# The two sigmoid gates of an attention and pooling decoder step as seven products of block sums instead of eight products of blocks

## The chip, the cores and the metric

The kernel runs on one core of one Trainium2 chip. The metric is the device time of the whole program in microseconds. Three runs of the kernel before gave 2081.78, 2081.12 and 2080.75 us, a median of 2081.12 us.

## The reference

One layer of a decoder trunk runs for 512 prompt tokens and 8 sample tokens, each 2048 wide, all in float32. One input projection feeds everything, attention and a pooling mixer follow, and the two branches are merged by gates:

```python
z = h @ w_in      # parts: q, k, v, qi, ki, wi, ga, u, gb, ma, mb
a  = (attn * silu(ga)) @ w_a_proj
bb = (pool * silu(gb)) @ w_b_proj
m  = sigmoid(ma) * a + sigmoid(mb) * bb
y  = x + gate * (m @ w_out)             # then a final RMSNorm
```

`ma` and `mb` are 2048 columns each, `pool` is 1024 wide, everything else in these lines is 2048 wide. The sample tokens choose the best 256 of their 2049 past positions (a top-k in rounds of 8) and attend to gathered rows of a paged cache.

## The kernel before

All 520 tokens (`TOK`) lie along the free axis, as two halves of 260 (`HALF`). The model width lies on the partitions in 16 slices (`KT`). Activations stand in SBUF as a rounded high part and a remainder (`act_hi`, `act_lo`). A weight tile is 128 columns of a matrix by all of its rows, 1 MB, and goes through four engines: SP loads it into `raw[p]` (line 308), ScalarE rounds it to `whi[p]` (`hi`, line 566), GpSimd takes the remainder `wlo[p]` in four subtractions of 128x512 (`lo`, line 465), and TensorE runs `tile` (line 1373): for each of 16 slices three products (high by high, high by low, low by high), each for both token halves, so 96 matmuls of 128x128 by 260. With `w_b_proj` there are 8 slices and 48 matmuls. `p` alternates between two sets of buffers, so the loading, rounding and splitting of one tile lie under the matmuls of the other. The order on each engine is the order in which its code is written, and semaphores join the engines.

The stages are numbered by the counts `Q_A` to `Q_G`. Those that matter here:

- D (from `Q_D`): four groups, each with two tiles of `u`, the pooling windows on VectorE, two tiles of `gb` and the small product with `w_pool` (line 1618). VectorE turns a gate into 1/(1+exp(-x)) (lines 1147 to 1154). One wait of PE between groups is for VectorE.
- E: 16 times a tile of `mb` and a half tile of `w_b_proj`. ScalarE takes the exponential, VectorE the reciprocal (line 1169) and one round of the sample top-k (lines 1165 to 1171). The products of both stay in SBUF (`big2`).
- F1: 16 tiles of `ma`. Between quarters of the tiles PE does the attention of the samples, GpSimd issues the gathers of the cache (line 533), four of them after a tile.
- F2: 16 tiles of `w_a_proj`. They need the attention rows, which come back from DRAM through `att_stage` and are rounded by ScalarE (lines 749, 750) and split by VectorE (lines 1196, 1197). Between quarters PE computes the adaLN gate in small products of 32 columns (line 1700).
- G: `w_out` in four chunks of 512 columns (line 1763). For each of 16 slices, four row tiles with three products each, and the samples with two products (`sm`, 128 columns wide, of which 16 hold something).

```python
for kk in range(4): ...
    trio = ((sm[:, k, :], wh), (sm[:, k, :], wl))
```

## Time and profile before

| | |
|---|---|
| median of 3 runs | 2081.12 us |
| the profiled execution | 2081.37 us |
| its span, first to last instruction | 2079.6 us |
| TensorE (PE) busy | 2009.0 us, 97% |
| VectorE (DVE) busy | 1140.8 us, 55% |
| GpSimd (POOL) busy | 863.1 us, 42% |
| ScalarE (ACT) busy | 494.9 us, 24% |
| mean granted TensorE clock | 0.988 |

Busy shares are of the span. They are means over stages that differ, so the stage tables in the rows below are what to read for any one stage. Beside the span about 1.8 us of the execution lie outside the first and last instruction.

### The profile page before, as it was taken

What the parts mean: (1) busy time and instruction counts of PE and PEld (TensorE: products, weight loads), DVE (VectorE), ACT (ScalarE), POOL (GpSimd) and SP (SyncE); (2) the same over time, 40 slices, a digit from 0 to 9 for tenths busy, and PEclk for the clock granted to TensorE, in tenths of its full rate; (3) what the DMA queues carried; (4) which work ended last, traced back from release to release, by engine and by line L of the source; (5) the groups of instructions that cost most, each with busy time, mean ns of one, the idle gap of its engine ahead of it and who ended that gap; (6) DMA issues with size and microseconds to landing.
All of it is one profiled execution on the core that took longest, in us unless ns stands there. A gap on an engine that the chain in (4) does not pass through costs nothing.

```text
span 2079.6 us, 35794 instructions
## 1 busy us (share of the span) xinstructions
PE 2009.0 (97%) x15122; PEld 1835.9 (88%) x15138; DVE 1140.8 (55%) x1510; ACT 494.9 (24%) x621; POOL 863.1 (42%) x700
## 2 busy tenths in 40 slices
PE   4789999999999999999999999999999999999997
PEld 1379999898999999999999999999999999887776
DVE  2246666576777777775556666667544611142223
ACT  3222222343222222221111211111122311132112
POOL 0044444554343443434444444444565443344441
PEclk9789999999999999999999999999999999999999
DMA  9953223444323323233333233334666564643222
GB/s 340 355 166 86 70 74 81 146 139 119 95 71 91 84 72 91 71 91 110 82 85 90 62 91 91 91 91 111 154 211 203 163 203 147 195 133 136 81 91 115
DMA packets 325060, 258.70 MB, mean 124 GB/s; under 512 B 6587, under 2 KB 275063, under 8 KB 323655
## 3 DMA queue, kind: packets, MB, share of 16 engines
q1 hardware_dynamic: 312943, 228.10, 37.4%
q0 software_dynamic: 5120, 16.77, 2.4%
q10 hardware_dynamic: 6912, 12.59, 1.9%
q8 instruction: 67, 1.10, 0.2%
q14 instruction: 18, 0.15, 0.0%
HBM read 246.43 MB, written 11.48 MB: 124 GB/s over the span
## 4 chain that ended last, share of the span: by engine, by line
PE 89%; DMA 4%; DVE 2%; ACT 1%; issue 1%; SPq 1%; POOL 1%; ACTq 0%; POOLq 0%; DVEq 0%
PE acc L1373 68%; PE ps L1763 9%; DMA ring<-in_w_ada 4%; PE ps L1569 2%; PE ps L1559 2%; PE ps L1443 1%; PE acc L1763 1%; PE ps L1549 1%; DVE big L1217 1%; PE ps L1700 1%; ACT whi L566 1%; PE ps L1481 1%; PE ps L1618 1%; PE acc L1387 1%; POOL wlo L465 1%
## 5 line engine op out<-in xcount | busy, mean ns | idle before, releaser
L465 POOL TENSOR_TENSOR wlo<-raw,whi 128x512 fp32r<-128x512 f32 (+1 forms) x616 | 789.3, 1312 | 1016.0 <-ACT whi L566 1016.0
L1373 PE MATMUL acc<-act_hi,whi 128*128 128x260 f32 x3904 | 810.4, 289 | 5.3 <-POOL wlo L465 2.9
L1373 PE MATMUL acc<-act_hi,wlo 128*128 128x260 f32 x3904 | 786.5, 283 | 0.0
L1373 PE MATMUL acc<-act_lo,whi 128*128 128x260 f32 x3904 | 784.8, 283 | 0.0
L1373 PEld LDWEIGHTS acc<-act_hi,whi 128*128 128x128 f32 x3904 | 604.2, 189 | 42.6 <-issue 37.0
L1373 PEld LDWEIGHTS acc<-act_hi,wlo 128*128 128x128 f32 x3904 | 601.7, 189 | 0.0
L1373 PEld LDWEIGHTS acc<-act_lo,whi 128*128 128x128 f32 x3904 | 601.5, 188 | 0.0
L566 ACT CAST whi<-raw 128x2048 fp32r<-128x2048 f32 (+1 forms) x154 | 280.8, 1824 | 1056.8 <-PE acc L1373 891.1
L1763 PE MATMUL ps<-whi,act_hi 128*128 128x512 f32 x256 | 101.3, 396 | 0.0
L1763 PE MATMUL ps<-whi,act_lo 128*128 128x512 f32 x256 | 101.2, 395 | 0.0
L1763 PE MATMUL ps<-wlo,act_hi 128*128 128x512 f32 x256 | 100.9, 394 | 0.0
L1260 DVE TENSOR_TENSOR big<-acc,big 128x520 f32<-128x520 f32 x16 | 11.2, 698 | 155.6 <-PE acc L1373 155.6
L1387 PE MATMUL acc<-ring,cWide 128*32 128x512 f32 x256 | 49.1, 862 | 37.5 <-DMA ring<-in_w_ada 34.9
L939 DVE TENSOR_TENSOR qiT<-acc,cosT 128x520 f32<-128x520 f32 x32 | 22.4, 699 | 107.9 <-PE acc L1373 107.9
L1387 PEld LDWEIGHTS acc<-ring,cWide 128*32 128x32 f32 x256 | 6.1, 125 | 68.2 <-DMA ring<-in_w_ada 64.1
L699 ACT ACTIVATE accS<-ps,misc 128x128 f32<-128x128 f32 (+1 forms) x64 | 32.9, 526 | 128.7 <-DVE misc L1083 128.7
L1167 DVE TENSOR_SCALAR e_back<-e_back 128x520 f32<-128x520 f32 x16 | 17.9, 1116 | 80.2 <-ACT e_back L737 80.2
L502 POOL COPY vcur<-vtok 128x512 f32 (+1 forms) x16 | 9.7, 609 | 123.1 <-PE ps L1559 111.7
L1763 PEld LDWEIGHTS ps<-whi,act_hi 128*128 128x128 f32 x256 | 48.0, 188 | 13.7 <-issue 2.4
L963 DVE SCALAR_TENSOR_TENSOR accS<-reluP,misc,accS 128x256 f32<-128x256 f32 (+2 forms) x48 | 58.9, 1278 | 0.4 <-ACT reluP L640 0.4
L1763 PEld LDWEIGHTS ps<-wlo,act_hi 128*128 128x128 f32 x256 | 48.1, 188 | 11.4
L1763 PEld LDWEIGHTS ps<-whi,act_lo 128*128 128x128 f32 x256 | 48.0, 187 | 11.5
(276 smaller groups left out, 2131.3 us busy)
## 6 DMA issues: line engine op xcount, KB each, us to landing
raw<-in_w_in SPq DMA_DIRECT2D x106, 1024.0 KB, 5.7
ring<-in_w_ada SPq DMA_DIRECT2D x32, 1024.0 KB, 14.2
raw<-in_w_a_proj SPq DMA_DIRECT2D x16, 1024.0 KB, 6.9
gate_unit<-in_w_ada SPq DMA_DIRECT2D x16, 1024.0 KB, 5.6
raw<-in_w_out SPq DMA_DIRECT2D x16, 1024.0 KB, 5.0
raw<-in_w_b_proj SPq DMA_DIRECT2D x16, 512.0 KB, 4.6
x_tok<-in_x_prompt SPq DMA_DIRECT2D x4, 1024.0 KB, 16.5
att_dram<-silu_ga ACTq DMA_DIRECT2D x16, 256.0 KB, 3.8
```

The costliest lines, as they stand in the source:

```text
L465: return nc.gpsimd.tensor_tensor(wlo[p][:, a:b], raw[p][:, a:b], whi[p][:, a:b].bitcast(F32), ALU.subtract)
L566: nc.scalar.copy(whi[p][:, 0:n], raw[p][:, 0:n]).then_inc(hi_ready[p], 1)
L699: last = nc.scalar.activation(prob[:, OFF[b]:OFF[b] + w], ps[:, bank, c:c + w], ACT.Exp, bias=nmq[:, b:b + 1], scale=ATT_SCALE, accum_out= ...
L939: v.tensor_tensor(halves(dst), accv[p], halves(cosT[:]), ALU.mult)
L963: last = v.scalar_tensor_tensor(a, reluP[:, OFF[b]:OFF[b] + (b + 1) * P], wiq[:, bass.ds((b - 1) * HEADS + h, 1)], a, ALU.mult, ALU.add)
L1217: v.reciprocal(big1[:, n - 1, :], e_back[:]).then_inc(S("sma_ready"), 1)
L1373: last = mm(acc[p][:, a, 0:HALF], w, x[:, k, a * HALF:(a + 1) * HALF], start=(k == 0 and n == 0), stop=(k == kt - 1 and n == 2))
L1387: last = mm(acc[c % 2][32 * k:32 * k + 32, 0, :], cWide[:, 4 * (u % 4) + k, :], ring[RING_AT[u]][:, k * 512:(k + 1) * 512], start=(u % 4 = ...
L1443: last = mm(ps[:, b - 1, 0:(b + 1) * P], qiT[p][:, b * P:(b + 1) * P], kiT[:, 0:(b + 1) * P], start=True, stop=True)
L1559: last = mm(ps[:, 3, kb * P:512], vcur[:, kb, :], probT[:, n * P:(n + 4 - kb) * P], start=(kb == 0), stop=(kb == 3))
L1569: last = mm(o, qT[:, b * P:(b + 1) * P], kT[:].rearrange("p k n -> p (k n)")[:, bass.ds((h // 4) * TOK, (b + 1) * P)] if not isinstance(h, ...
L1763: last = mm(o, x, w, start=(k == 0 and n == 0), stop=(k == KT - 1 and n == len(trio) - 1))
```

## The change

The columns of `mb` and `ma` are taken in 16 pairs of tiles (`PAIRS`, `mb` first). The matrix of a pair is cut in four blocks, two halves of the rows by two tiles of 128 columns, and the activations in four blocks, two halves of the slices by two halves of the tokens. Eight products of blocks become seven products of sums of blocks (Winograd's form). A product (`block`) has 8 slices and one token half: 24 matmuls of 260 columns, so a pair has 168 matmuls where two tiles had 192.

- Three sums of activation blocks are made once, on GpSimd in stage D (`token_sums`, `token_low`), the last by VectorE in the first pair.
- Weight blocks 0 to 3 of 512 KB stand once each in the two `raw` buffers (`load_block`). Four of the seven weight operands are sums, made by VectorE (`block_sum`, 128x1024) into `wsum`, which is the same memory as `wlo`. ScalarE rounds every operand (`pair_high`, 128x1024), GpSimd takes its remainder in two subtractions of 128x512 (`pair_low`, 14 in a pair). Products 0, 5 and 6 use blocks 0, 1 and 3 as they are. High and low parts have four slots for seven products (`SLOT`).
- VectorE adds the products to four quarters of the pair (`quarter`, seven times, 128x260), ScalarE takes one exponential of 128x1040, VectorE adds 1, and SP stores the result to DRAM (`keep_gates`). The gates of `ma` come back in two loads, those of `mb` one by one (`load_mb`), and the reciprocals are taken then.
- `w_b_proj` is moved behind `w_a_proj` (stage X), the pooled rows wait in DRAM. `w_pool` is loaded in two parts. Eight rounds of the sample top-k move to stage D (`top_round(HEADS + j)`), eight to the first eight pairs.
- In `w_out` the samples of four slices are computed side by side in four groups of 32 output columns of the array, in plain float32 from `raw`, without the split, and summed after.
- Most new semaphores are old ones that count on (`since`, `counts`).

```diff
+PAIRS = 16
+SLOT = (0, 1, 2, 3, 0, 1, 3)
+PLAIN = {0: 0, 5: 1, 6: 3}
+SUMS = {1: 1, 2: 2, 3: 3, 4: 4}
...
+    tok_sum = [at(f"tok_sum{n}", A2 + 16640 * n + 8320, [P, 8, HALF]) for n in range(3)]
...
+    wsum = [at(f"wsum{p}", 99328 + 8192 * p, [P, 2048]) for p in range(2)]
...
+    sm = at("sm", Z, [P, KT, 32])
...
+    def block_of(b):
+        return raw[b // 2][:, 1024 * (b % 2):1024 * (b % 2) + 1024]
+    def slot_hi(i):
+        return whi[SLOT[i] // 2][:, 1024 * (SLOT[i] % 2):1024 * (SLOT[i] % 2) + 1024]
+    def slot_lo(i):
+        return wlo[SLOT[i] // 2][:, 1024 * (SLOT[i] % 2):1024 * (SLOT[i] % 2) + 1024]
+    def slot_sum(i):
+        return wsum[SLOT[i] // 2][:, 1024 * (SLOT[i] % 2):1024 * (SLOT[i] % 2) + 1024]
...
+        def load_block(g, b):
+            c = (C_MB if g < 8 else C_MA) + 256 * (g % 8) + P * (b // 2)
+            sp.dma_start(block_of(b).rearrange("p (k n) -> p k n", n=P),
+                         w_in[1024 * (b % 2):1024 * (b % 2) + 1024, c:c + P].rearrange("(k p) n -> p k n", p=P)
+                         ).then_inc(counts(f"block_landed{b}"), 16)
...
+                sp.wait_ge(lo_ready[0], Q_W)
+                load_block(0, 0)
+                load_block(0, 1)
+                sp.wait_ge(lo_ready[1], Q_W)
+                load_block(0, 2)
+                load_block(0, 3)
...
+        def keep_gates(g):
+            sp.wait_ge(*since("gate_one", g + 1))
+            sp.dma_start(one_dram[2 * g:2 * g + 2].rearrange("t p n -> p t n"), cbuf[g % 2][:]
+                         ).then_inc(counts(f"gate_kept{g % 2}"), 16)
+        def load_att(n):
+            k = (n + 8) % KT
+            if n >= STAGES:
+                sp.wait_ge(S("att_split"), n - STAGES + 1)
+            sp.dma_start(att_stage[n % STAGES][:], att_dram[k]).then_inc(stage_landed[n % STAGES], 16)
+        for g in range(PAIRS):
+            if g:
+                keep_gates(g - 1)
+            if g + 1 < PAIRS:
+                sp.wait_ge(*since("sum_ready", 4 * g + 4))
+                sp.wait_ge(*since("pair_lo", 7 * g + 1))
+                load_block(g + 1, 0)
+                load_block(g + 1, 2)
+                sp.wait_ge(*since("pair_lo", 7 * g + 6))
+                load_block(g + 1, 1)
+                sp.wait_ge(*since("pair_lo", 7 * g + 7))
+                load_block(g + 1, 3)
+        sp.wait_ge(*since("sum_ready", 4 * PAIRS))
+        sp.wait_ge(*since("pair_lo", 7 * PAIRS - 1))
+        load(Q_W, 0, cols(w_a, 0), first=True)
...
+        def load_mb(j):
+            if j >= 2:
+                sp.wait_ge(S("m_ready"), j - 1)
+            sp.dma_start(mb_back[j % 2][:], one_dram[j]).then_inc(counts(f"mb_landed{j % 2}"), 16)
...
+        def token_sums(k):
+            t1, t2, t3 = (tok_sum[n][:, k:k + 2, :] for n in range(3))
+            u1, u3 = (tok_part[n][:, k:k + 2, :] for n in (0, 2))
+            minus(t1, token_part(act_hi, k, RIGHT), token_part(act_hi, k, LEFT))
+            minus(u1, token_part(act_lo, k, RIGHT), token_part(act_lo, k, LEFT))
+            minus(t3, token_part(act_hi, k + 8, RIGHT), token_part(act_hi, k, RIGHT))
+            pool_chain.step(minus(u3, token_part(act_lo, k + 8, RIGHT), token_part(act_lo, k, RIGHT)))
+            plus(t3, t3, u3)
+            pool_chain.step(plus(t1, t1, u1))
+            pool_chain.step(minus(t2, token_part(act_hi, k + 8, RIGHT), t1))
+            plus(t2, t2, token_part(act_lo, k + 8, RIGHT)).then_inc(S("token_summed"), 1)
...
+        for m in range(1, 8):
+            lo(Q_D + m, 0)
+            if m <= 4:
+                token_sums(2 * m - 2)
+            lo(Q_D + m, 1)
+            if m >= 4:
+                token_low(2 * m - 8)
+        def pair_low(g, i):
+            pool.wait_ge(*since("pair_hi", 7 * g + i + 1))
+            if i in (1, 2):
+                pool.wait_ge(*since("sum_ready", 4 * g + i + 1))
+            source = block_of(PLAIN[i]) if i in PLAIN else slot_sum(i)
+            minus(slot_lo(i)[:, 0:512], source[:, 0:512], slot_hi(i)[:, 0:512].bitcast(F32))
+            minus(slot_lo(i)[:, 512:1024], source[:, 512:1024], slot_hi(i)[:, 512:1024].bitcast(F32)
+                  ).then_inc(S("pair_lo"), 1)
...
+        for g in range(PAIRS):
+            for i in range(7):
+                pair_low(g, i)
+                if g >= 8 and i in (4, 6):
+                    sample_rows(2 * (g - 8) + (i == 6))
...
+        def pair_high(g, i):
+            if i in PLAIN:
+                b = PLAIN[i]
+                act.wait_ge(*since(f"block_landed{b}", 16 * (g + 1)))
+                if i:
+                    act.wait_ge(*since("prod_done", 7 * g + i - 3 + (i == 6)))
+                elif g:
+                    act.wait_ge(*since("prod_done", 7 * g - 2))
+                else:
+                    act.wait_ge(unit_done[0], Q_W)
+                source = block_of(b)
+            else:
+                act.wait_ge(*since("sum_ready", 4 * g + SUMS[i]))
+                source = slot_sum(i)
+            nc.scalar.copy(slot_hi(i), source).then_inc(counts("pair_hi"), 1)
...
+        for g in range(PAIRS):
+            n, c = 2 * (g - 8), cbuf[g % 2]
+            pair_high(g, 2)
+            pair_high(g, 3)
+            sample_exp(n)
+            if g:
+                gate_exps(g - 1)
+            if g >= 2:
+                act.wait_ge(*since(f"gate_kept{g % 2}", 16 * (g // 2)))
+            snap(g, 0, c[:, 0, LEFT])
+            pair_high(g, 4)
+            if g:
+                act.wait_ge(*since("quarter_done", 7 * g - 2))
+            snap(g, 1, pbuf[:])
+            pair_high(g, 5)
+            if g == 0:
+                act.wait_ge(*since("last_sum", 1))
+                nc.scalar.copy(last_hi, last_sum[:, 0:8, RIGHT]).then_inc(counts("last_hi"), 1)
+            sample_keys(n)
+            if n == 2:
+                first_rows()
+            sample_exp(n + 1)
+            pair_high(g, 6)
+            if g + 1 < PAIRS:
+                pair_high(g + 1, 0)
+                pair_high(g + 1, 1)
...
+        def top_round(n):
+            a = scoreS[:, 0:PAST + 1]
+            step(v.max(max8[0:NB], a))
+            step(v.max_index(idx8[:], max8[0:NB], a))
+            v.tensor_copy(idxS[:, 8 * n:8 * n + 8], idx8[:])
+            step(v.match_replace(a, max8[0:NB], a, TAKEN))
...
+                top_round(HEADS + j)
...
+        def block_sum(g, i, a, b, free):
+            if free is not None:
+                dve.wait_ge(*free)
+            v.tensor_tensor(slot_sum(i), a, b, ALU.add if i == 1 else ALU.subtract
+                            ).then_inc(counts("sum_ready"), 1)
+        def landed(g, *blocks):
+            for b in blocks:
+                dve.wait_ge(*since(f"block_landed{b}", 16 * (g + 1)))
+        def first_sums(g):
+            landed(g, 2, 3)
+            block_sum(g, 1, block_of(2), block_of(3), since("prod_done", 7 * g - 1) if g else (unit_done[0], Q_W))
+            landed(g, 0)
+            dve.wait_ge(*since("sum_ready", 4 * g + 1))
+            block_sum(g, 2, slot_sum(1), block_of(0),
+                      since("prod_done", 7 * g - 4) if g else (unit_done[1], Q_W))
...
+            block_sum(g, 3, block_of(1), slot_sum(2), since("prod_done", 7 * g) if g else None)
+        def fourth_sum(g):
+            block_sum(g, 4, block_of(0), block_of(2), since("prod_done", 7 * g + 1))
...
+        def quarter(g, i, dst, a, b, former):
+            if i is not None:
+                dve.wait_ge(*since("prod_done", 7 * g + i + 1))
+            if former:
+                dve.wait_ge(*since("quarter_done", 7 * g + former))
+            v.tensor_tensor(dst, a, b, ALU.add).then_inc(counts("quarter_done"), 1)
...
+        first_sums(0)
+        for g in range(PAIRS):
+            n, c = 2 * (g - 8), cbuf[g % 2]
+            third_sum(g)
+            if g:
+                after_fourth(g - 1, cbuf[(g - 1) % 2])
+            sample_att(n - 1)
+            sample_prob(n)
+            fourth_sum(g)
+            if g:
+                add_one(g - 1)
+            else:
+                dve.wait_ge(unit_done[1], Q_W)
+                dve.wait_ge(S("token_low"), 4)
+                last_block_sums()
+            sample_pages(n)
+            sample_pst(n)
+            sample_out(n)
+            after_sixth(g, c)
+            if 0 < g < 8:
+                top_round(24 + g)
+            sample_prob(n + 1)
+            after_third(g, c)
+            sample_att(n)
+            if g == 0:
+                last_block_low()
+            sample_pages(n + 1)
+            sample_pst(n + 1)
+            after_seventh(g, c)
+            if g + 1 < PAIRS:
+                first_sums(g + 1)
+            sample_out(n + 1)
+            after_second(g, c)
+            if g == 0:
+                top_round(24)
...
+        def block(g, i):
+            x_hi, x_lo = (
+                (act_hi[:, 0:8, LEFT], act_lo[:, 0:8, LEFT]), (tok_hi[0], tok_lo[0]), (tok_hi[1], tok_lo[1]),
+                (act_hi[:, 8:16, RIGHT], act_lo[:, 8:16, RIGHT]), (tok_hi[2], tok_lo[2]),
+                (act_hi[:, 8:16, LEFT], act_lo[:, 8:16, LEFT]), (last_hi, last_lo))[i]
+            pe.wait_ge(*since("pair_lo", 7 * g + i + 1))
+            for k in range(8):
+                wh, wl = slot_hi(i)[:, k * P:(k + 1) * P], slot_lo(i)[:, k * P:(k + 1) * P]
+                for n, (w, x) in enumerate(((wh, x_hi), (wh, x_lo), (wl, x_hi))):
+                    last = mm(banks[i], w, x[:, k, :], start=(k == 0 and n == 0), stop=(k == 7 and n == 2))
+            last.then_inc(counts("prod_done"), 1)
...
+                    if i == 4:
+                        last = mm(acc[0][32 * kk:32 * kk + 32, 0, :], sm[:, k, :], raw[p][:, kk * 512:(kk + 1) * 512],
+                                  start=(kq == 0), stop=(kq == 3))
+                        continue```

Three places of the order of instructions. First the queue of SP. Before, between the load of the page table and stage F1, one loop loads a tile of `w_in` and one of `w_b_proj` (the loop's bookkeeping is in the rows):

```order
L390 DMA pti<-in_page_table 8x16
L391 UNCONDITIONAL_BRANCH
L308 ISA [waits lo_ready0]
L308 DMA raw_52<-in_w_in 128x16x128
L308 ISA [waits lo_ready1]
L308 DMA raw_53<-in_w_b_proj 128x8x128
```

In the changed kernel the same place holds this, where `raw_52` has blocks 0 and 1, `raw_53` blocks 2 and 3, and `idx_acc` counts `gate_one`:

```order
L459 DMA pti<-in_page_table 8x16
L434 DMA raw_52<-in_w_in 128x8x128 [waits pair_lo,H_ready]
L434 DMA raw_53<-in_w_in 128x8x128
L434 DMA raw_52<-in_w_in 128x8x128 [waits pair_lo]
L434 DMA raw_53<-in_w_in 128x8x128 [waits pair_lo]
L464 DMA one_dram<-cbuf_139 128x2x520 [waits idx_acc]
```

A load used to wait for the remainder of the tile two before it. Now the last load of a pair, block 3, waits for the seventh remainder of the pair before. Next VectorE from the last gate of stage D. Before:

```order
L1154 SCALAR_TENSOR_TENSOR s_back<-ps,misc,e_back 128x520 [waits mix_mm,acc_free1]
L1158 TENSOR_TENSOR pool_lo<-s_back,pool_hi 128x520 [waits pg_ready,pool_hi_ready]
```

In the changed kernel (`x_landed0` to `x_landed3` count the landings of the blocks, `H_ready` the sums):

```order
L1415 SCALAR_TENSOR_TENSOR s_back<-ps,misc,e_back 128x520 [waits mix_mm,acc_free1]
L1362 MAX misc<-scoreS 8x8
L1363 MAX_INDEX idx_157<-misc,scoreS 8x8 [waits dve_chain]
L1364 COPY idxS<-idx_157 8x8 [waits dve_chain]
L1365 MATCH_REPLACE scoreS<-misc,scoreS 8x2049
L1448 TENSOR_TENSOR wsum_137<-raw_53 128x1024 [waits x_landed3,x_landed2,unit_done0,out_pool,dve_chain]
L1448 TENSOR_TENSOR wsum_138<-wsum_137,raw_52 128x1024 [waits unit_done1,H_ready,x_landed0]
L1448 TENSOR_TENSOR wsum_138<-raw_52,wsum_138 128x1024 [waits H_ready,x_landed1]
```

The first sums of the first pair stand behind a round of the top-k, and the first sum needs block 3. Last, GpSimd in a pair; the four rows for products 1 and 2:

```order
L635 TENSOR_TENSOR wlo_56<-wsum_137,whi_54 128x512 [waits H_ready,act_hi_ready]
L635 TENSOR_TENSOR wlo_56<-wsum_137,whi_54 128x512
L635 TENSOR_TENSOR wlo_57<-wsum_138,whi_55 128x512 [waits H_ready,act_hi_ready]
L635 TENSOR_TENSOR wlo_57<-wsum_138,whi_55 128x512
L635 TENSOR_TENSOR wlo_57<-wsum_138,whi_55 128x512 [waits act_hi_ready]
```

Before, a tile had four such subtractions behind one wait (`hi_ready`). Product 1 waits for the second sum and product 2 for the third, since a remainder overwrites the sum that it is taken from.

## Rows read from the trace of the kernel before

**Rows 1.** Windows by stage: us, busy us (count) of PE, PEld, DVE, ACT, POOL; clock; DMA.

```profile
1158.40:1435.00 276.60, 276.60 (x2306) 276.53 (x2304) 190.32 (x143) 55.85 (x49) 126.39 (x127) 1.00 0.35 89
1435.00:1644.00 209.00, 206.84 (x1820) 198.93 (x1819) 111.91 (x155) 52.26 (x73) 117.00 (x98) 1.00 0.59 175
```

**Rows 2.** Windows of the tile matmuls (line 1373) alone: PE and PEld busy.

```profile
1158.37:1434.97 276.60, 276.60 (x2304) 276.56 (x2304) 1.00 0.35 89
1508.04:1608.29 100.25, 85.71 (x672) 81.80 (x672) 1.00 0.66 209
1644.07:1657.58 13.51, 12.05 (x98) 11.63 (x97) 1.00 0.64 197
```

**Rows 3.** Waits in 1158.4 to 1644: who, for whom, total us, times, longest.

```profile
POOL wlo L465 <- ACT whi L566: 236.8, 33, 10.0
...
PE acc L1373 <- POOL wlo L465: 1.7, 1, 1.7
```

**Rows 4.** Timeline of POOL: start, length, what.

```profile
1611.53 5.21 POOL L465 TENSOR_TENSOR wlo<-raw,whi 128x512 fp32r<-128x512 f32 x4 [5.83 <-ACT whi L566]
...
1516.89 1.01 POOL L533 DMA_INDIRECT ksel<-in_cache_k,rowT  x1 [0.15 <-issue]
1518.20 1.00 POOL L533 DMA_INDIRECT ksel<-in_cache_k,rowT  x1 [0.30 <-issue]
```

**Rows 5.** Issues of DMA: count, KB, median us to landing; then one on SP's timeline.

```profile
raw<-in_w_in SPq DMA_DIRECT2D x106, 1024.0 KB, 5.7
raw<-in_w_b_proj SPq DMA_DIRECT2D x16, 512.0 KB, 4.6
att_dram<-silu_ga ACTq DMA_DIRECT2D x16, 256.0 KB, 3.8
...
1616.77 0.38 SPq L308 DMA_DIRECT2D raw<-in_w_a_proj  x1
```

**Rows 6.** Groups of DVE and ACT by form: busy us, mean ns.

```profile
L1174 DVE TENSOR_TENSOR big<-acc,s_back 128x520 f32 x16 | 11.2, 700 | 5.1 <-DVE scoreS L1171 5.1
L1169 DVE RECIPROCAL s_back<-e_back 128x520 f32<-128x520 f32 x16 | 54.4, 3402 | 0.6
...
L749 ACT CAST act_hi<-att_stage 128x512 fp32r<-128x512 f32 x16 | 9.9, 620 | 4.2 <-DMA att_stage<-att_dram 3.4 <-PE acc L1373 0.7
L566 ACT CAST whi<-raw 128x1024 fp32r<-128x1024 f32 x15 | 15.8, 1050 | 50.9 <-PE acc L1373 50.9
L566 ACT CAST whi<-raw 128x2048 fp32r<-128x2048 f32 x139 | 265.1, 1907 | 1005.9 <-PE acc L1373 840.2 <-PE ps L1763 103.5 <-PE acc L1763 41.4
```

**Rows 7.** Timeline of DVE and POOL where both read SBUF.

```profile
184.49 1.67 DVE L944 TENSOR_TENSOR qiT<-qiT,swp 128x520 f32<-128x520 f32 x1
185.57 1.74 POOL L465 TENSOR_TENSOR wlo<-raw,whi 128x512 fp32r<-128x512 f32 x1
...
1856.06 6.79 POOL L465 TENSOR_TENSOR wlo<-raw,whi 128x512 fp32r<-128x512 f32 x4 [5.56 <-ACT whi L566]
```

**Rows 8.** Timeline of DVE from the end of stage D into stage E.

```profile
1162.28 0.76 DVE L1154 SCALAR_TENSOR_TENSOR s_back<-ps,misc,e_back 128x520 f32<-128x520 f32 x1
...
1164.35 2.28 DVE L1165 MAX8 misc<-scoreS 8x8 f32<-8x2049 f32 x1
...
1179.64 2.27 DVE L1171 MATCH_REPLACE8 scoreS<-misc,scoreS 8x2049 f32<-8x2049 f32 x1
```

**Rows 9.** Windows of `w_out`'s matmuls (line 1763), then PE's timeline around one adaLN product.

```profile
1853.80:2067.90 214.10, 209.54 (x896) 167.61 (x896) 1.00 0.30 103
...
1726.92 1.07 PE L1700 MATMUL ps<-gate_unit,gate_wide 128*32 128x512 f32 x8
1727.91 0.51 PE L1373 MATMUL acc<-act_hi,whi 128*128 128x260 f32 x2
```

**Rows 10.** Windows early in the program: us, busy of PE, PEld, DVE, ACT, POOL; clock.

```profile
96.50:119.40 22.90, 14.65 (x64) 6.10 (x64) 5.23 (x13) 5.28 (x8) 5.48 (x4) 0.50 0.97 316
...
123.80:130.00 6.20, 6.20 (x54) 6.20 (x54) 6.20 (x7) 1.41 (x3) 3.79 (x3) 1.00 0.16 42
```

568 lines of the change are left out of this document (351 added, 217 removed), and 3 rows, old and new, of the table COUNTS_ON.

## The prediction

> **What bounds the kernel now.** I read the stage windows first. From 1158.4 to 1644 us, where both gates are computed, TensorE is busy for 276.6 of 276.6 and 206.84 of 209.0 us at the full clock [rows 1], VectorE for 69% of the first stretch and GpSimd for 46% and 56%. The waits say the same from the other side: ScalarE and GpSimd wait for TensorE, and TensorE waits for GpSimd once, 1.7 us [rows 3]. So the kernel is bound by the number of matmuls and their pace. The pace is read from stage E: 2304 matmuls of 260 columns in 276.6 us, 0.12 us each [rows 2]. A tile of 96 takes 11.52 us, a pair of tiles 23.04.
>
> By count alone the change saves 24 matmuls in each of 16 pairs, 384 x 0.12 = 46 us. The question is whether the operands of the seven products come as fast as 168 x 0.12 = 20.16 us a pair. Before, GpSimd gave a tile its remainders in 5.21 us [rows 4], 10.4 us a pair, and had half its time free. Now it makes 14 subtractions of 128x512 in a pair, at 5.21 / 4 = 1.303 us: 18.2 us.
>
> **The loop through block 3.** This is the step that decides. The first sum of a pair reads blocks 2 and 3. Block 3 has one place, it is the operand of product 6 of the pair before, and SP loads its successor only after the seventh remainder. So each pair closes a ring:
>
> - the seventh remainder ends, SP issues: 0.03 us (1611.53 + 5.21 = 1616.74 on GpSimd, 1616.77 on SP) [rows 4, 5];
> - 512 KB land: 4.6 us, the row of `w_b_proj`, which has the same shape. The bounds are 3.8 (256 KB) and 5.7 (1 MB) [rows 5]. I take 4.6, since block 1 is issued 2.6 us earlier on the same queue. With 0.1 us to VectorE: 4.7;
> - sums 1 and 2, one after the other, as the remainder of product 1 overwrites what sum 2 reads. A VectorE operation of 520 takes 0.70 us [rows 6]; 504 elements more at 0.96 a ns make 1.23, 1.17 from start to start. Two with their handoffs: 2.45 us. The rounding of product 1 (1.05 us [rows 6]) lies under the second;
> - the remainders of products 1 to 6: 12 x 1.303 = 15.6 us. That of product 0 lies under the landing.
>
> That is 22.8 us, already 2.6 us above the matmuls, whatever TensorE does.
>
> **The price of two engines at one memory port.** A VectorE operation with two SBUF inputs that meets a running GpSimd operation waits for its end and then holds the next one up: 520 elements took 1.67 instead of 0.70 us, and GpSimd's subtraction 1.74 instead of 1.30 [rows 7], so 0.45 us lost to GpSimd. In the same way four subtractions took 6.79 instead of 5.21 us [rows 4, 7]. A sum of 1024 elements then costs GpSimd 0.45 + 0.52 = about 1.0 us. Sums 3 and 4 fall in its busy time (2.0), the two quarter sums of 260 from SBUF cost about 0.2 each, and the addition of 1 over 1040 elements 0.45. Together 2.85 us, between 0 (all in GpSimd's pauses) and 5.4 (the first two sums too, and 0.7 for the addition). I take 2.85, since GpSimd pauses only while it waits for the first sums. The ring is 25.65 us. The quarter sums that read PSUM cost nothing: such an operation took 0.70 us in stage E beside a busy GpSimd [rows 6]. The Trainium skill (GPSIMD Engine Reference, Specifications) says that GpSimd's SBUF interface is shared with VectorE, with contention from instructions with two SBUF inputs or in a two-port mode; by it and by the rows it is the same operations that pay, and the page has no price.
>
> A plain pair thus takes 25.65 us against 23.04 before, and TensorE stands idle for 5.5 us of it.
>
> **Both gates.** Times are from 1158.37, where `mb` starts.
>
> - Entry: the first sum stands behind the last gate of stage D (its last operation ends at 1162.28 + 0.76 = 1163.04) and a round of the top-k, three passes of 2.27 us and a copy, 7.0 us [rows 8]: 1170.1, so 11.7 us.
> - Pair 0: VectorE also makes 12 sums and 4 remainders of 520 for the last activation block, 0.6 to 1.7 us each with GpSimd at work, and ScalarE casts 2080 elements: about 6 us over a plain one. Pair 1: a round of 7.0 us stands before sum 3, which is needed 2.6 us after sum 2: 5 us over. Pairs 2 to 9: plain. Ten pairs: 256.5 + 11 = 267.5 us.
> - Pairs 10 to 14 hold the gathers, 32 in all. They start 1.31 us apart [rows 4]. With eight of them GpSimd has 18.2 + 10.5 + all four sums and the rest at the port 4.9 = 33.6 us of work in a pair and becomes the bound by itself. Pairs with 6, 8, 8, 8 and 2 gathers: 31 + 3 x 33.6 + 28.2 = 160 us. Before, a tile with sample work took 100.25 / 7 = 14.3 us [rows 2], 28.6 a pair.
> - Pair 15 from its first sum to the end of product 6: 2.45 + 15.6 + 2.85 and 4 us by which the products trail: 25 us.
>
> Sum 464.2 us. Before: 16 x 11.52 = 184.3 for `mb`, 209.0 for `ma` and its start [rows 1], 393.3. The change adds 70.9 us where a count of matmuls says minus 46.
>
> **The other parts.**
>
> - Stage D: 32 additions and subtractions of 520 and 12 more of the remainders on GpSimd, 44 x 1.3 = 57 us in a stage of 200 us. Each group of eight stands between the remainders of two tiles: 10.5 us where the second has 11.5 us less 1.9 for its rounding [rows 6]. Some of it will be late: 2 us (0 to 6). The eight rounds of the top-k fit into VectorE's gaps between groups.
> - First tile of `w_a_proj`: it took 13.51 us instead of 11.52 [rows 2]. After the last products ScalarE now has two halves of the weight (2.1), 16 slices of attention (9.9), one exponential (1.2) and the next weight (1.9), 15.1 us [rows 6], where most slices used to be rounded under the tile before. With the last slice's way 17.5 us: plus 4 (0 to 8).
> - `w_b_proj`: 768 matmuls as before, 92 us; in a half tile of 5.76 us VectorE has 3.4 + 0.7 + 0.7 [rows 6], GpSimd 2.9 + 1.3. Hidden, barely; if not, 0.5 us a tile.
> - Into `w_out`: rounding and remainder of its first weight, 1.9 + 5.2 us, now have a half tile of 5.76 us as cover and a remainder of 1.3 us ahead: plus 2 (0 to 4).
> - `w_out`: 128 matmuls at 209.54 / 896 = 0.234 us go, 29.9 us. Sixteen groups of four slices come, at 1.0 us for the same shape in the adaLN product (1726.92 to 1727.91) [rows 9] and 0.1 for the change of form: 17.6 us. Minus 12.3 (10 to 14).
>
> The sum: 70.9 + 2 + 4 + 2 - 12.3 = plus 66.6 us. On the profiled execution's own 2081.37 us, 0.25 above the median, that is 2148 us.
>
> **The rivals.**
>
> - No price at the port: the sums fall into pauses of GpSimd, the ring is 22.8 us and the pairs with gathers about 28.6. Ten pairs lose 28 us, the others 20, entry and end 8: 2092 us. For it: the first two sums do fall into GpSimd's one pause. Against: sums 3 and 4 follow them at once, when the pause is over.
> - Faster: TensorE stays the bound, because the remainders or the landing are quicker than these rows. Then 16 x 20.16 + 24.7 for the sample work (209.0 - 184.3) + 11.7 - 3 = 356 us, 37 less than before, and with the other parts 2040 us. The point from which it decides is a ring of about 22 us, where the gates cost what `w_out` gives back. It would take a landing of 3.8 us and no price at the port at once, and that is still 22.0.
> - The clock: TensorE now waits in every pair. The granted clock was 0.50 from 96.5 to 119.4 us, with TensorE busy for 14.65 of 22.9 us, and 1.00 when it was busy throughout [rows 10]. In a pair it would be busy for 79%. If products 1 to 3 run at the lower level of 1.2 GHz, 5.76 us each, product 3 ends after 17.3, its slot's rounding and the seventh remainder follow (1.05 + 2.6), then landing, sums and remainder 1 (4.7 + 2.45 + 2.6): 30.8 us a ring, 5 more in ten pairs: 2199 us. By the Trainium skill (TensorE: Matmul & The Clock Gate, HAM oscillation) a loop in which TensorE waits for a DMA each time round loses its clock each time round; by that rule this is the case to expect. Against it: a slower TensorE waits less, and the pauses are in two pieces of some 3.5 and 1.5 us.
> - The gates' gain is just used up and nothing changes: it needs a ring of 22 us as above.
>
> **How the numbers follow.** The ring with the port 0.62 (2148, its own range 2125 to 2170 by the bounds above), without the port 0.13 (2092), the clock 0.15 (2150 to 2199), TensorE bound 0.07 (2040), no change 0.03. Within 0.2%, 4 us, is what a measurement of this kernel can't tell from no change. Faster 0.08, same 0.03, slower 0.89. The range goes from 2092, which leaves 0.1 and a little below, to 2195.
>
> **What the changed profile would show.** TensorE's busy share between 1160 and 1620 us near 80% with two waits in each pair, before product 1 and before product 2, for GpSimd; seven remainders of 2.6 us and one pause of GpSimd of some 4 us, ended by VectorE; first sums that wait for the landing of `raw`; starts of pairs 25.6 us apart, then 33. VectorE's sums at 1.2 us in the pause and over 2 us outside it. The prediction is wrong if the pairs start 20 to 23 us apart, if block 3 lands before the last remainder's end plus 4 us, or if the granted clock falls below 0.95 in the pairs.

## The result

The changed kernel takes 2165.09 us (median of 4 runs, 2164.24 to 2167.22), the kernel before 2080.93 us (4 runs, 2079.76 to 2081.78). The ratio is 1.0407, with a 95% interval of 1.0393 to 1.0421: 84 us slower, where the prediction said 2148 us with a range of 2092 to 2195.

The stage windows of the changed kernel, to be held against [rows 1]: both gates, `w_a_proj`, `w_b_proj` with the way into `w_out`, and `w_out` with the tail. Columns as there.

```profile
1159.30:1619.70 460.40, 375.65 (x2972) 362.57 (x2970) 341.65 (x369) 149.26 (x185) 355.81 (x254) 0.92 0.44 128
1619.70:1851.80 232.10, 215.22 (x1674) 195.12 (x1673) 86.10 (x75) 46.09 (x59) 94.29 (x76) 0.95 0.64 196
1851.80:1948.10 96.30, 92.66 (x770) 92.28 (x768) 78.75 (x52) 29.33 (x33) 66.54 (x79) 0.99 0.46 133
1948.10:2165.40 217.30, 205.39 (x904) 147.08 (x904) 56.98 (x98) 48.62 (x64) 87.38 (x62) 0.97 0.33 117
```

TensorE was busy throughout the gates; now for 376 of 460 us (82%), and GpSimd for 77%. Stage by stage, from the starts and ends of TensorE's groups in the two profiled executions (before, `w_b_proj` ran between the tiles of `mb`; its 92.2 us are 768 products at 0.12 us, an estimate, and the gates are the rest of 485.7):

| | before, us | after, us | measured | predicted |
|---|---|---|---|---|
| up to the start of the gates | 1158.4 | 1159.3 | +0.9 | +2 |
| both gates | 393.5 | 460.4 | +66.9 | +70.9 |
| `w_a_proj`, all 16 tiles | 209.7 | 232.1 | +22.4 | +4 |
| `w_b_proj` | 92.2 | 93.0 | +0.8 | 0 |
| into `w_out` | | | +3.3 | +2 |
| `w_out` | 214.1 | 205.6 | -8.5 | -12.3 |
| sum | | | +85.8 | +66.6 |

The gates by the starts of the first sum: entry 11.8 us, pair 0 33.4, pair 1 30.3, pairs 2 to 7 148.6 (24.8 each), pair 8 30.6, pair 9 27.2, pairs 10 to 14 153.8, pair 15 to its last product 24.7; together 460.4.

**A plain pair** is one of pairs 2 to 7. GpSimd's timeline over pair 4 and into pair 5, which starts at 1308.07 (start, length, line, operation; a row may stand for several instructions in a row):

```profile
1286.44 12.40 POOL L635 TENSOR_TENSOR wlo<-wsum,whi 128x512 fp32r<-128x512 f32 x8 [4.72 <-DVE wsum L1448]
1298.81 2.54 POOL L635 TENSOR_TENSOR wlo<-raw,whi 128x512 fp32r<-128x512 f32 x2
1301.65 2.54 POOL L635 TENSOR_TENSOR wlo<-raw,whi 128x512 fp32r<-128x512 f32 x2 [0.31 <-ACT whi L923]
1304.53 2.53 POOL L635 TENSOR_TENSOR wlo<-raw,whi 128x512 fp32r<-128x512 f32 x2 [0.33 <-ACT whi L923]
```

and VectorE's over the start of the same pair:

```profile
1283.76 1.23 DVE L1448 TENSOR_TENSOR wsum<-raw 128x1024 f32<-128x1024 f32 x1 [1.40 <-issue]
1285.08 1.23 DVE L1448 TENSOR_TENSOR wsum<-wsum,raw 128x1024 f32<-128x1024 f32 x1
1286.55 2.25 DVE L1448 TENSOR_TENSOR wsum<-raw,wsum 128x1024 f32<-128x1024 f32 x1
1289.06 1.95 DVE L1448 TENSOR_TENSOR wsum<-raw,raw 128x1024 f32<-128x1024 f32 x1
```

The ring can be read off: first sum at 1283.76, first remainder 2.7 later, the seventh remainder ends at 1304.19, SP's timeline has the load of block 3 at 1304.23, and the next first sum starts 3.84 us after that. 24.3 us in all. But VectorE stood still for only 0.37 us before that sum (from 0.32 to 1.77 us before those of pairs 3 to 8, 0.8 on average), so a second chain, through VectorE's own work, lies right behind the ring; experiment 1 shows it. In the pause of GpSimd a sum takes 1.23 us; the third and fourth, beside it, 2.25 and 1.95, and eight of its subtractions take 12.40 instead of 8 x 1.25 = 10.0. The waits of pair 5 (engine, tile and line; what it waited for; us, times, longest) show TensorE behind GpSimd once (in pairs 2 and 3 twice), and GpSimd behind the sums:

```profile
POOL wlo L635 <- DVE wsum L1448: 3.7, 1, 3.7
PE acc L2063 <- POOL wlo L635: 2.5, 1, 2.5
```

The clock falls inside a pair. Windows of pair 4 (engines as above, then granted clock, DMA share, GB/s): TensorE's wait, and the stretch of products 1 and 2 at one half:

```profile
1286.60:1290.00 3.40, 0.01 (x1) 0.00 (x0) 3.40 (x4) 1.95 (x3) 3.40 (x3) 1.00 0.01 2
1291.60:1295.00 3.40, 3.40 (x18) 3.40 (x17) 1.12 (x1) 1.01 (x3) 3.40 (x3) 0.50 0.40 135
```

**The first tiles of `w_a_proj`.** Windows with the busy time of TensorE and of its weight loads, granted clock, DMA share and GB/s: first tile, second and third.

```profile
1625.90:1645.90 20.00, 15.87 (x96) 15.69 (x97) 0.74 0.92 324
1645.90:1664.40 18.50, 11.75 (x99) 11.57 (x97) 0.89 0.86 265
1664.40:1678.70 14.30, 14.30 (x97) 14.30 (x98) 0.79 0.96 294
```

The second tile's products are done in some 12 us and then TensorE stands for 6.75 us; the third takes 14.3 us, at a granted clock of 0.79. The waits of 1619 to 1665 and SP's queue say why:

```profile
POOL wlo L582 <- ACT whi L752: 28.2, 2, 21.8
ACT whi L752 <- DMA raw<-in_w_a_proj: 20.5, 2, 17.7
PE acc L1741 <- DVE act_lo L1441: 10.1, 2, 6.0
PE acc L1741 <- POOL wlo L582: 6.8, 1, 6.8
```

```profile
1632.30 0.44 SPq L464 DMA_DIRECT2D one_dram<-cbuf  x1
1640.36 0.38 SPq L503 DMA_DIRECT2D big<-one_dram  x1
1640.78 0.58 SPq L506 DMA_DIRECT2D pool_raw<-pool_dram  x1
1641.41 3.62 SPq L363 DMA_DIRECT2D raw<-in_w_a_proj  x1
```

The load of the third tile is issued at 1641.41, behind the store of the last gates (1632.30), the wait of 8 us for that store, and two loads of 2 MB that use the same DMA engines (324 and 265 GB/s in the first two tiles). ScalarE stands for 17.7 us until its weight is there.

### The profile page after: what moved, and what is told of

It reads as the page before. It is cut to its first block and busy times, and to the rows that moved or that the text cites. A ratio compares the mean times of both kernels' runs of the same rounds, so it can differ in the third digit from the quotient of the medians.

```text
span 2165.4 us, 35272 instructions
## 1 busy us (share of the span) xinstructions
PE 1992.7 (92%) x14738; PEld 1801.7 (83%) x14754; DVE 1334.6 (62%) x1662; ACT 565.2 (26%) x730; POOL 1109.3 (51%) x864
## 5 line engine op out<-in xcount | busy, mean ns | idle before, releaser
L582 POOL TENSOR_TENSOR wlo<-raw,whi 128x512 fp32r<-128x512 f32 (+1 forms) x488 | 619.5, 1300 | 753.4 <-ACT whi L752 732.2
L1741 PE MATMUL acc<-act_hi,whi 128*128 128x260 f32 x2880 | 604.7, 291 | 19.7 <-DVE act_lo L1441 10.1
L1741 PE MATMUL acc<-act_hi,wlo 128*128 128x260 f32 x2880 | 582.4, 284 | 0.0
L1741 PE MATMUL acc<-act_lo,whi 128*128 128x260 f32 x2880 | 581.6, 284 | 0.0
L1741 PEld LDWEIGHTS acc<-act_hi,whi 128*128 128x128 f32 x2880 | 449.3, 190 | 53.7 <-issue 45.7
L1741 PEld LDWEIGHTS acc<-act_lo,whi 128*128 128x128 f32 x2880 | 446.9, 190 | 0.0
L1741 PEld LDWEIGHTS acc<-act_hi,wlo 128*128 128x128 f32 x2880 | 446.4, 190 | 0.0
L752 ACT CAST whi<-raw 128x2048 fp32r<-128x2048 f32 (+1 forms) x121 | 217.2, 1795 | 862.8 <-PE acc L1741 622.2
L635 POOL TENSOR_TENSOR wlo<-wsum,whi 128x512 fp32r<-128x512 f32 x128 | 200.7, 1602 | 90.2 <-DVE wsum L1448 90.2
L2063 PE MATMUL acc<-tok_hi,whi 128*128 128x260 f32 x384 | 117.6, 306 | 52.7 <-POOL wlo L635 52.7
L2063 PE MATMUL acc<-act_hi,whi 128*128 128x260 f32 x512 | 151.3, 296 | 12.2 <-DVE act_lo L1518 6.0
L2063 PE MATMUL acc<-act_lo,whi 128*128 128x260 f32 x512 | 149.1, 291 | 0.0
L2063 PE MATMUL acc<-act_hi,wlo 128*128 128x260 f32 x512 | 148.6, 290 | 0.0
L635 POOL TENSOR_TENSOR wlo<-raw,whi 128x512 fp32r<-128x512 f32 x96 | 125.8, 1335 | 12.7 <-ACT whi L923 12.4
L2063 PEld LDWEIGHTS acc<-tok_hi,whi 128*128 128x128 f32 x384 | 79.5, 207 | 57.2 <-DVE cbuf L1483 28.8
L2063 PE MATMUL acc<-tok_lo,whi 128*128 128x260 f32 x384 | 115.2, 300 | 0.0
L2063 PE MATMUL acc<-tok_hi,wlo 128*128 128x260 f32 x384 | 115.1, 300 | 0.0
L2063 PEld LDWEIGHTS acc<-act_hi,whi 128*128 128x128 f32 x512 | 100.8, 197 | 15.4 <-DVE cbuf L1483 8.4
L923 ACT CAST whi<-wsum 128x1024 fp32r<-128x1024 f32 x64 | 67.2, 1050 | 163.5 <-DVE wsum L1448 156.0
## 6 DMA issues: line engine op xcount, KB each, us to landing
raw<-in_w_in SPq DMA_DIRECT2D x74, 1024.0 KB, 5.7
ring<-in_w_ada SPq DMA_DIRECT2D x32, 1024.0 KB, 14.3
raw<-in_w_in SPq DMA_DIRECT2D x64, 512.0 KB
raw<-in_w_a_proj SPq DMA_DIRECT2D x16, 1024.0 KB, 8.4
gate_unit<-in_w_ada SPq DMA_DIRECT2D x16, 1024.0 KB, 5.2
raw<-in_w_out SPq DMA_DIRECT2D x16, 1024.0 KB, 5.2
raw<-in_w_b_proj SPq DMA_DIRECT2D x16, 512.0 KB, 4.1
```

The lines of the kernel that those rows point to most:

```text
L582: return nc.gpsimd.tensor_tensor(wlo[p][:, a:b], raw[p][:, a:b], whi[p][:, a:b].bitcast(F32), ALU.subtract)
L635: return nc.gpsimd.tensor_tensor(out, a, b, ALU.subtract)
L752: nc.scalar.copy(whi[p][:, 0:n], raw[p][:, 0:n]).then_inc(hi_ready[p], 1)
L923: nc.scalar.copy(slot_hi(i), source).then_inc(counts("pair_hi"), 1)
L1741: last = mm(acc[p][:, a, 0:HALF], w, x[:, k, a * HALF:(a + 1) * HALF], start=(n_k == 0 and n == 0), stop=(n_k == kt - 1 and n == 2))
L2063: last = mm(banks[i], w, x[:, k, :], start=(k == 0 and n == 0), stop=(k == 7 and n == 2))
```

## The experiments

Twelve kernels, each timed beside runs of the kernel before (2080.1, 2080.75 and 2080.76 us in the three groups). Differences below are between medians, against the changed kernel's 2165.1 where nothing else is said.

**1. A second place for block 3.**

```diff
-    def block_of(b):
+    def block_of(b, g=0):
+        if b == 3 and g % 2:
+            return spare[:]
...
                 load_block(g + 1, 2)
+                load_block(g + 1, 3)
...
-                sp.wait_ge(*since("pair_lo", 7 * g + 7))
-                load_block(g + 1, 3)
```

> The changed kernel, with a second place for block 3 in the odd pairs, so that it is loaded together with blocks 0 and 2 and no longer waits for the seventh remainder. Ring theory (the loop through block 3 sets the pace of a plain pair): the landing of 4.7 us leaves the loop, GpSimd's own 18.2 us of remainders and what it loses at the memory port become the bound, so plain pairs go from 24.4 to 22 to 23.2 us and the kernel becomes 10 to 20 us faster than the changed one (2145 to 2155). Rival, TensorE is the bound once the landing is away: plain pairs of 20.2 to 20.8 us, over 35 us faster (2125 or less). Rival, the pace is set by something else (the clock or GpSimd alone): plain pairs stay at 24.4, no change (2165).

Measured 2154.92 us (2153.09 to 2157.37), 10.2 less. Pairs 3 to 7 last 119.4 / 5 = 23.9 us instead of 124.6 / 5 = 24.9. The landing was on the path, but taking it away gives only 1 us a pair: the next loop is nearly as long. VectorE's timeline at the end of a pair of this kernel shows it. VectorE waits for product 2, and from then on it never stands still: a quarter sum, a round of the top-k (7.2 us, of which the last pass is shown), four more quarter sums, and the first sum:

```profile
1296.31 0.43 DVE L1484 TENSOR_TENSOR cbuf<-acc,cbuf 128x260 f32<-128x260 f32 x1 [4.97 <-PE acc L2064]
1301.58 2.27 DVE L1366 MATCH_REPLACE8 scoreS<-misc,scoreS 8x2049 f32<-8x2049 f32 x1
1303.88 0.96 DVE L1484 TENSOR_TENSOR cbuf<-acc,cbuf 128x260 f32<-128x260 f32 x2
1304.76 1.55 DVE L1484 TENSOR_TENSOR cbuf<-pbuf,cbuf 128x260 f32<-128x260 f32 x2
1306.23 1.21 DVE L1449 TENSOR_TENSOR wsum<-raw,spare 128x1024 f32<-128x1024 f32 x1
```

The loop runs from sum 1 over the remainder of product 1 to the start of that product (6.3 us), over products 1 and 2 to VectorE (7.6 us), and through VectorE's queue back to sum 1 (9.9 us): 23.9 us. The round of the top-k stands in it. No kernel here takes the round out of these pairs. The first sum waits for product 5 too, which starts at about 1301.8 and at 0.12 us a matmul ends near 1304.7, an estimate; so without the round a pair would be at most some 1.5 us shorter.

**2. TensorE's pause filled.**

```diff
+            if g < 8:
+                for r in range(22):
+                    mm(ps[:, 0, 0:HALF], act_hi[:, 0, 0:P], act_hi[:, 1, LEFT], start=(r == 0), stop=(r == 21))
             block(g, 1)
```

> The changed kernel with 22 extra products of 260 columns (discarded results) in TensorE's pause before product 1 of pairs 0 to 7. Clock theory (the granted clock falls to one half in nearly every pair after this pause, and the slow product 1 lengthens the pair): with the pause filled the clock stays at 1.0, product 1 takes 2.8 instead of 3.9 us, pairs 0 to 7 shorten by 1 us or more each, 8 us or more in all (2157 or less). Ring theory (product 1 is hidden behind the loop through block 3): the clock rises, the pairs stay at 24.4 us and the time within 3 us of the changed kernel (2162 to 2168).

Measured 2167.57 us (2161.85 to 2168.94): no gain. The windows of pairs 3 to 7, of the changed kernel and of this one (all engines, then granted clock, DMA share, GB/s):

```profile
1258.90:1383.50 124.60, 108.92 (x841) 107.85 (x840) 93.42 (x91) 43.99 (x50) 99.85 (x70) 0.93 0.39 107
```

```profile
1257.10:1378.40 121.30, 116.26 (x952) 114.43 (x951) 93.71 (x91) 44.17 (x50) 99.98 (x70) 1.00 0.40 109
```

The clock comes back to 1.00 and the five pairs shorten by 3.3 us in all, to 24.3 each. So the lower clock costs 0.7 us a pair on average here, not 5, and what it gave back was gone again by the end of the gates, in pairs 9 to 14 (the first sum of pair 8 came 5.1 us earlier than in the changed kernel, that of pair 15 0.8 us).

**3. Both together**, with 16 extra products instead of 22.

> The kernel with a second place for block 3 (2154.9), with 16 extra products of 260 columns in TensorE's pause before product 1 of pairs 0 to 7. There the plain pairs still lasted 23.9 us, with product 1 at 3.9 to 4.5 us instead of 2.9. Clock theory (with block 3 out of the way the loop goes through sums 1 and 2, the remainder of product 1, products 1 to 5 and back to the first sum, so the slow product 1 is on it): with the pause filled pairs 1 to 7 shorten by 1.0 to 1.5 us, 6 to 10 us in all (2145 to 2149). Rival, GpSimd with the port, or VectorE's round of the top-k before the last quarters, sets 23.9: no change (2153 to 2157), though the clock is at 1.0.

Measured 2155.89 us (2153.83 to 2157.52), the same as with block 3 alone. Pairs 3 to 7 are 117.8 / 5 = 23.6 us, so product 1's pace is worth 0.3 of them: product 1 is over sooner, and TensorE then waits 0.9 us for the remainder of product 2, which needs the third sum. The clock theory in its strong form fell twice. The time agrees with the rival on record, by which VectorE's round of the top-k or GpSimd sets the pace.

**4 and 5. Two more VectorE additions in pairs 1 to 7**, with both inputs in SBUF, and as a twin with one in PSUM (`ps[:, 0:2, :]` in place of the first).

```diff
+                if g < 8:
+                    for _ in range(2):
+                        step(v.tensor_tensor(spare[:]..., act_hi[:, 2:4, 0:512].bitcast(F32),
+                                             act_hi[:, 0:2, 0:512].bitcast(F32), ALU.add))
```

> The changed kernel with two more VectorE additions of 128x1024 in each of pairs 1 to 7, whose result is thrown away; both inputs in SBUF. Port theory (a VectorE operation with two SBUF inputs that meets a running GpSimd operation holds GpSimd up, 0.95 to 1.0 us for 1024 elements): 2 us more for each of these pairs in the loop through block 3, 14 us slower than the changed kernel in all (2179), less where one falls into GpSimd's pause. Rival, VectorE has free time in a pair and only its own queue counts: 0 to 4 us, and the same as in the twin with one input in PSUM.

> The twin of the kernel before it in this list: the same two VectorE additions of 128x1024 in pairs 1 to 7, but one of the inputs in PSUM. Port theory: no loss at the port, within 3 us of the changed kernel (2162 to 2168), and at least 8 us faster than the twin. Rival, VectorE's queue counts: as slow as the twin. The additions last 1.1 to 1.2 us here and about 2.2 in the twin where GpSimd works.

Measured 2177.04 us (2173.51 to 2179.96) and 2169.09 us (2166.11 to 2171.46): 12 and 4 more, 8 between the twins. The extra operation itself, in the view of its tile (min/median/max ns), first with SBUF inputs, then with PSUM:

```profile
L1580 DVE TENSOR_TENSOR spare<-act_hi x14: 2182/2251/2300, 1220.5 to 1379.6; 128x1024 f32<-128x1024 f32 x14
```

```profile
L1580 DVE TENSOR_TENSOR spare<-ps,act_hi x14: 1210/1218/1225, 1222.1 to 1372.0; 128x1024 f32<-128x1024 f32 x14
```

And GpSimd's eight subtractions beside them, in the same order:

```profile
1292.45 14.33 POOL L636 TENSOR_TENSOR wlo<-wsum,whi 128x512 fp32r<-128x512 f32 x8 [5.22 <-DVE wsum L1449]
```

```profile
1290.37 12.40 POOL L636 TENSOR_TENSOR wlo<-wsum,whi 128x512 fp32r<-128x512 f32 x8 [5.03 <-DVE wsum L1449]
```

14.33 against 12.40: 0.97 us of GpSimd's time for each addition of 1024 elements from SBUF, nothing for one that reads PSUM. The prediction had estimated 1.0. Pairs 1 to 7 last 8.7 us longer than in the twin, 1.2 us each rather than 1.9, since GpSimd's two short pauses of 0.3 us disappear first.

**6. One subtraction of 1024 instead of two of 512.**

```diff
-            minus(slot_lo(i)[:, 0:512], ...)
-            minus(slot_lo(i)[:, 512:1024], ...).then_inc(S("pair_lo"), 1)
+            minus(slot_lo(i), source, slot_hi(i).bitcast(F32)).then_inc(S("pair_lo"), 1)
```

> The changed kernel with each remainder of a product in one GpSimd subtraction of 128x1024 instead of two of 128x512. If the second instruction costs a start of its own of 0.05 to 0.2 us, six remainders in the loop give back 0.3 to 1.2 us a pair, 4 to 15 us in all (2150 to 2161). Rival, the port: VectorE's sums that meet a remainder now wait up to 2.5 us for its end instead of 1.3, which takes back the gain or more: 2163 to 2175.

Measured 2166.17 us (2162.84 to 2168.86): no change, as the rival said. A remainder takes 2.40 us instead of 2.51, but sum 3 now waits for a longer instruction (3.3 us in the median, 2.2 in the changed kernel):

```profile
L635 POOL TENSOR_TENSOR wlo<-wsum,whi x64: 2340/2404/3406, 1173.6 to 1608.2; 128x1024 fp32r<-128x1024 f32 x64
L1446 DVE TENSOR_TENSOR wsum<-raw,wsum x16: 1225/3309/3347, 1173.6 to 1599.2; 128x1024 f32<-128x1024 f32 x16
```

Up to pair 9 this kernel was 4.6 us ahead (its first sums of pairs 1 and 9 lie 204.9 us apart, not 209.5), at the end of the gates level.

**7. The two loads of 2 MB behind the third and fourth tile of `w_a_proj`.**

```diff
         for n in range(2, 2 * 8):
             load(Q_W + n // 2, n % 2, cols(w_a, P * n))
+            if n == 3:
+                late_loads()        # big2[:, 8:16] and pool_raw, moved from above
```

> The changed kernel, with the two loads of 2 MB (the stored gates of ma and the pooled rows) moved on SP's queue behind the loads of the first w_a tiles. Queue theory (the third tile of w_a waits because its load stands behind 4 MB of others): ScalarE's wait of 17.7 us for it shortens to under 8, the third tile starts some 8 to 15 us earlier, the clock keeps its full pace there, and the kernel is 7 to 18 us faster than the changed one (2147 to 2158). Rival, the 22.4 us of the stage come from ScalarE's chain of attention slices (the second tile waits for them as well): under 4 us faster. Rival, the loads come too late for VectorE's products of the gates: the wait moves into the first tiles' outputs, no gain.

Measured 2157.87 us (2157.58 to 2158.51), 7.2 less. From the first to the third tile it is 31.2 us, not 38.5, and the third takes 11.4, not 14.3. Of the stage's 22.4 us these 10 were the queue's; the gates of this profiled execution happened to be 3 us longer. The first tile is still 19.6 us.

**8. Also the order within the first tile.**

```diff
         for n in range(8): att_high(n)
+        act.wait_ge(*since("prod_done", 7 * PAIRS))
         hi(Q_W, 1, first=True)
         for n in range(8, KT): att_high(n)
+        gate_exps(PAIRS - 1)        # was after the third slice; add_one on VectorE likewise
```

> The kernel with the late loads of 2 MB (2157.9), and in the first tile of w_a_proj the rest put in order as well: all 16 attention slices are rounded and split before the last exponential and the last addition of 1, and the first half of the stored gates is loaded behind the attention rows. Theory (of the 19.6 us of the first tile, ScalarE's wait of 3.6 us for the last gate, its exponential of 1.1 and its wait of 2.2 for the staged rows are on the chain): the first tile shortens by 4 to 7 us, the kernel to 2151 to 2154. Rival, VectorE's splits (0.84 us a slice, and 2.7 where GpSimd works) are the chain by themselves: under 2 us.

Beyond the lines shown, SP also loads the first half of the stored gates behind the attention rows, and the store of the last gates moves to the late loads. Measured 2155.07 us (2151.33 to 2157.35), 2.8 less than experiment 7 (2157.58 to 2158.51); the runs do not overlap, if only by 0.2 us. The profile is clearer. Windows of the first three tiles:

```profile
1629.50:1645.20 15.70, 14.29 (x97) 13.88 (x97) 0.84 1.01 330
1645.20:1656.70 11.50, 11.50 (x98) 11.50 (x97) 1.00 0.77 218
1656.70:1668.30 11.60, 11.60 (x99) 11.60 (x98) 1.00 1.07 378
```

The first tile is 4 us shorter. ScalarE's waits for the last gate (3.6 us) and for the staged rows (2.4 us) are gone. Which of the moves did it is not separated.

**9. Two rounds of the top-k moved, out of the entry and out of the end of pair 0.**

```diff
-                top_round(HEADS + j)
+                if j < 7:
+                    top_round(HEADS + j)
...
+            if g in (1, 2):
+                top_round(21 + 2 * g)
             after_sixth(g, c)
+            if g in (1, 2):
+                top_round(22 + 2 * g)
```

> The changed kernel with two rounds of the sample top-k moved: the one at the end of the stage of gb and u, and the one in pair 0, both into pairs 1 and 2, as second rounds. By the terms of the prediction the entry shortens by 7 us (11.8 to under 5) and pairs 0 and 1 by up to 5 us, 8 to 12 us faster (2153 to 2157). Rival, the two rounds come back in pairs 1 and 2, since VectorE has no 7 us free there: 0 to 4 us faster.

Measured 2157.91 us (2153.05 to 2162.83), 7.2 less. The entry is 4.6 us instead of 11.8 and pair 1 25.8 instead of 30.3; pairs 2 and 3 take 25.9 and 26.5 instead of 24.1 and 24.9. So the terms for the entry and for pair 1 were right (the round written at the end of pair 0 stands before the third sum of pair 1). Pair 0 stays at 33.4 us, as its surplus has nothing to do with the top-k.

**10. The gathers taken off GpSimd** (the rows fetched are the first of the cache and not the chosen ones, so the attention of the samples is of other rows).

```diff
-                if g >= 8 and i in (4, 6):
-                    sample_rows(2 * (g - 8) + (i == 6))
...
+            fetch_rows(n)          # ScalarE issues two plain loads of 128 rows for each, same waits
```

> The changed kernel with the 32 gathers of the sample rows taken off GpSimd: ScalarE issues plain loads of as many rows of the cache instead, at about the same places. The rows are not the chosen ones, so the attention of the samples is of other rows. GpSimd theory (in pairs 10 to 14 GpSimd with eight gathers of 1.3 us each is the bound): the periods of 31 to 34 us fall to 24.4 to 26, the kernel becomes 25 to 40 us faster than the changed one (2125 to 2140). Rival, the chain of the sample attention through TensorE, VectorE and ScalarE sets these pairs: they stay at 30 us or more, under 12 us faster.

Measured 2167.87 us (2164.93 to 2169.49): no gain. Pairs 10 to 14 take 152.9 us, 153.8 in the changed kernel. GpSimd is busy for 20 of 32 us there instead of 27, and has new waits. The waits of 1450 to 1595 us:

```profile
POOL wlo L635 <- ACT whi L921: 31.3, 9, 5.4
PE ps L2050 <- DVE oS L1567: 14.3, 3, 6.0
ACT whi L921 <- issue: 11.0, 4, 5.4
```

ScalarE now stands in front of its own DMAs, up to 5.4 us, and GpSimd waits 31 us for its roundings. The kernel removed one load and made new waits, so it does not say that GpSimd's gathers cost nothing. It says that they are not the only thing of that length there. The changed kernel's own waits in the same window:

```profile
PE ps L2017 <- DVE pS L1530: 11.8, 3, 4.1
```

TensorE waits 4 us in each of three pairs for the scaling of the samples' probabilities, an operation of 128x256 that took 0.35 us before. What it meets is told in the last section. It does not set the length of these pairs by itself: in experiment 7's kernel, where only one of the eight scalings took 5 us, pairs 10 to 14 lasted 156.4 us.

**11. Experiments 1, 8 and 9 together.**

> The changed kernel with the second place for block 3, with the order of the first w_a_proj tile of the kernel before last in this list, and with the two rounds of the top-k moved, all together. If they are apart in time and add up: 10 + 12 + 10 us faster than the changed kernel, 2133 (2128 to 2140), still over 50 us slower than the kernel before. Rival, each gives back what the others gained, in the pairs with gathers: over 2143. It would be below 2081 only if TensorE became the bound in the plain pairs, and their pace with block 3 apart was 23.4 us against 20.2.

Measured 2132.44 us (2131.81 to 2135.25), 32.7 less, where the three apart gave 10.2, 10.0 and 7.2. They add up, with 5 us on top whose cause no run separates, and the kernel is still 52 us slower than the one before (ratio 1.0253, 1.0236 to 1.0270).

**12. The kernel before, with only the samples of `w_out` changed.**

```diff
-    sm = at("sm", Z, [P, KT, P], F32R)
+    sm = at("sm", Z, [P, KT, 32])
...
+        dve.wait_ge(S("m_ready"), KT)
+        v.tensor_copy(sm[:, :, 0:NB], big2[:, :, SEQ:TOK]).then_inc(S("sm_ready"), 1)
```

and the groups of four slices as in the changed kernel.

> The kernel before with nothing changed but the samples in w_out, computed in plain float32 for four slices side by side. Expected by the term of the prediction (minus 12.3, 10 to 14) and by the 8.5 us that the stage of w_out shortened in the changed kernel: 8 to 12 us faster than before (2069 to 2073). Rival, the gain was in part a gift of the changed stages ahead of it: under 5 us faster. Rival, the groups of four run slower where the clock has not fallen: no change.

Measured 2069.86 us (2067.86 to 2070.60); ratio 0.9955, 0.9938 to 0.9971. That is 10.3 us less than the runs of the kernel before beside it (2077.36 to 2080.87), under 1% but clear of them. `w_out` takes 202.9 us between its first and last product instead of 213.9, from start to start. Windows of its two kinds of products, the row tiles and the samples:

```profile
1851.30:2056.60 205.30, 184.12 (x768) 142.19 (x766) 1.00 0.33 113
1851.30:2056.60 205.30, 17.05 (x128) 2.55 (x128) 1.00 0.33 113
```

17.05 us for the 16 groups of four slices, against 17.6 predicted.

## Why the prediction was right, and where not

- **What bounds a plain pair: right, by a narrow margin.** The ring measured 24.3 us, predicted 25.65. Its parts: from the first sum to the first remainder 2.7 (2.45 predicted), landing with its handoffs 3.9 (4.7), six remainders with port and handoffs 17.7 (18.45). The landing sat at the low bound from the 256 KB row, below the 4 us that the text named as a sign of being wrong. Experiment 1 shows that the landing was on the path, and that the ring stood only 1 us above a loop that the prediction does not have.
- **The port: right in size.** 0.97 us of GpSimd's time for 1024 elements, against 1.0 (experiments 4 and 5). In the ring it came to 2.4 us, against 2.85.
- **"TensorE bound" was further off than the rival said.** It put the deciding point at a ring of 22 us. With the landing out of the ring the pairs stay at 23.9, on the second loop, through products 1 and 2, the round of the top-k and the quarter sums. The prediction counts a round of the top-k in the entry and in pair 1 alone.
- **The clock: the fall was real, the price not.** The text called itself wrong if the granted clock fell below 0.95 in the pairs; it is 0.93 over pairs 3 to 7, so the clock did fall, to one half for 3.4 us in pair 4. The rule of the Trainium skill (TensorE: Matmul & The Clock Gate, HAM oscillation) is of a loop that waits for a DMA; this trace agrees with it in that the clock falls again in a loop with a wait each time round, here of 2.5 to 3.8 us and for GpSimd's remainder. The rival's 5 us a pair did not come: experiments 2 and 3 give 0.3 to 0.7.
- **Entry, pair 0, pair 1, pair 15: right** (11.8, 33.4, 30.3 and 24.7 us against 11.7, 31.7, 30.7 and 25), and experiment 9 bears out the two top-k rounds of entry and pair 1.
- **"Pairs 2 to 9: plain": wrong for pair 8.** It lasts 30.6 us, and pair 9 27.2. That the ten pairs still sum to 270.1 us, against 267.5, is luck: pairs 2 to 7 came out 5.3 us short of the forecast, pairs 8 and 9 6.5 us over it. The computation of the pages and positions stands in pair 8, and VectorE is busy for 29.55 of 30.5 us: ten operations of 8x256 take 1.26 to 1.40 us each beside GpSimd's subtractions (the last of which ends at 1398.65 + 8.21 = 1406.86), the same ones take 0.34 and 0.41 as soon as GpSimd pauses. The first two of VectorE's rows at this moment, and GpSimd's last one:

```profile
1405.77 1.37 DVE L1435 SCALAR_TENSOR_TENSOR rowf<-rowf 8x256 f32<-8x256 f32 x1
1407.18 0.34 DVE L1434 TENSOR_SCALAR rowf<-rowf,ptf 8x256 f32<-8x256 f32 x1
```

```profile
1398.65 8.21 POOL L635 TENSOR_TENSOR wlo<-raw,whi 128x512 fp32r<-128x512 f32 x6
```

- **Pairs 10 to 14: size near, cause not shown.** 153.8 us against 160. The prediction gave GpSimd 33.6 us of work in a pair. In pair 12 it is busy for 27.0 of 31.7 and, with the 0.3 us between its eight gathers, occupied for 29.4. Experiment 10 left the pairs as long. Which of GpSimd, the samples' chain over the delayed scaling and ScalarE's queue is to be mended first stays open: no kernel here mends two of them together.
- **The step that failed: "First tile of `w_a_proj` ... plus 4 (0 to 8)".** The stage cost 22.4. The prediction counted ScalarE's slices and not what SP issues there. Experiment 7 puts 10 us of it on the queue, experiment 8 another 4 on the order of the first tile. Some 8 stay, for most of which the first wait accounts: from the last product to the first of the tile TensorE stands for 6 us. GpSimd's split of its weight ends at 1625.7, just before that product; the load was issued only at 1612.7, since the pairs held the buffers to the end. No kernel here changes this wait.
- **`w_out`: 8.5 where 12.3 was said.** Alone it gives 11.0 (experiment 12), inside 10 to 14. In the changed kernel the granted clock was 0.50 to 0.56 for the first 6 us of `w_out`, after the wait of 3.3 us ahead of it; in experiment 7's kernel it was 1.00 there, and the stage took 202.9.

Of the 17 us between 2148 and 2165, the stage of `w_a_proj` alone explains 18; the other misses, from -4 to +3.8 us, cancel to under 1 us, by luck. (On the profiled execution, 2 us above the median, the miss is 19.2.)

## What to carry to other kernels

A product saved on TensorE is worth nothing where the loop that makes its operands is the longer one: count that loop (landing, sums, rounding, remainder, and what two engines cost each other) before the products, and then the next loop behind it, since taking a landing of 3.8 us out of the first gave 1 us a pair. Where a change puts a store and reloads on a queue, read what else that queue issues behind them; here 4 MB ahead of one weight tile cost 10 us, where the forecast had allowed 4 for the whole place. A change made of many parts may hold one that wins by itself: here the four-fold samples of `w_out`, 10 us by themselves, were hidden in a loss of 84.

## What the runs showed of the hardware that was not expected

A small VectorE operation in SBUF can wait for a whole run of GpSimd subtractions. VectorE's scaling of 128x256, then GpSimd at the same time, in the changed kernel:

```profile
1490.17 5.00 DVE L1530 TENSOR_SCALAR pS<-pS,misc 128x256 f32<-128x256 f32 x1
```

```profile
1490.05 4.96 POOL L635 TENSOR_TENSOR wlo<-raw,whi 128x512 fp32r<-128x512 f32 x4
```

The operation takes 0.35 us in the kernel before, 0.5 to 0.8 in five of its eight places here, and 5.00, 5.54 and 5.04 us in three, where four subtractions follow one another; it ends 0.15 us after the last of them. In experiment 7's kernel it took 4.99 us at one of these places, beside four subtractions, and 0.47 us at a place where it began 0.3 us before the end of a run of two; it ended 0.16 us after that run. In the kernel of experiment 10, where GpSimd stands still at those three places, it is 0.35 there. GpSimd loses nothing (4.96 us for four). Neighbouring operations with two inputs waited for one subtraction, about 1 us. Why this one waits for four no run tells.
